# Attention scores by one key block and two heads in one PSUM bank, with rotary queries zero-padded to 128 rows, in a hybrid pooling and latent-attention layer

**Profile.** The page is one execution under the profiler, slowest core; times in us unless marked ns, Lnnn a source line. Parts: engine busy times, 40 slices in busy tenths (PEclk is TensorE's granted clock), DMA queues, the critical chain, the costliest instruction groups (busy, mean ns, idle before and its releaser), DMA issues.

```text
span 355.3 us, 8871 instructions; the slowest of 8 cores (350.6 to 355.3 us)
## 1 busy us (share of the span) xinstructions
PE 328.5 (92%) x2838; PEld 209.9 (59%) x2838; DVE 214.0 (60%) x453; ACT 219.1 (62%) x476; POOL 66.3 (19%) x130
## 2 busy tenths in 40 slices
PE   4999898788899999999999999999999999999990
PEld 2345455757466756675777567856766556755540
DVE  1456566448699489757884777437764356135554
ACT  2697565675565956496749765766655556645624
POOL 2566341012026031012001210012000100001003
PEclk9999999989999999999999999999999999999997
DMA  6999989704765430541054101500041004000033
GB/s 140 205 237 193 208 190 150 150 3 73 174 215 193 150 121 0 165 132 50 0 155 130 60 3 61 180 0 3 2 177 62 2 3 146 33 2 2 1 121 118
DMA packets 11054, 35.58 MB, mean 100 GB/s; under 512 B 1377, under 2 KB 1905, under 8 KB 11010
## 3 DMA queue, kind: packets, MB, share of 16 engines
q1 hardware_dynamic: 8418, 27.41, 24.4%
q0 software_dynamic: 2448, 7.08, 13.4%
q10 hardware_dynamic: 144, 0.52, 0.5%
HBM read 33.70 MB, written 8.39 MB: 118 GB/s over the span
## 4 chain that ended last, share of the span: by engine, by line
PE 81%; DMA 8%; issue 4%; ACT 3%; POOL 2%; DVE 1%; POOLq 0%; ACTq 0%; DVEq 0%
PE bank L496 15%; PE bank L528 13%; PE bank L587 9%; PE bank L612 9%; PE bank L592 6%; PE bank L478 6%; PE bank L420 5%; DMA wag<-w_ag 4%; DMA wpi<-w_pi 3%; PE bank L392 2%; PE bank L449 2%; PE bank L551 1%; PE bank L399 1%; PE bank L408 1%; PE bank L460 1%
## 5 line engine op out<-in xcount | busy, mean ns | idle before, releaser
L727 ACT ACTIVATE pTb<-bank 128x512 bf16<-128x512 f32 x112 | 60.8, 595 | 35.0 <-PE bank L592 34.8
L993 POOL TENSOR_SCALAR stat<-stat 128x1 f32<-128x1 f32 (+1 forms) x31 | 10.6, 343 | 207.3 <-DVE junk L971 140.5
L587 PE MATMUL bank<-qa,keys 128*128 128x256 bf16 (+1 forms) x320 | 45.8, 262 | 1.9 <-ACT pTd L737 0.6
L612 PE MATMUL bank<-Vaug,pTb 128*128 128x129 bf16 x512 | 44.0, 221 | 0.0
L612 PEld LDWEIGHTS bank<-Vaug,pTb 128*128 128x128 bf16 x512 | 32.9, 98 | 11.1 <-issue 5.3
L587 PEld LDWEIGHTS bank<-qa,keys 128*128 128x128 bf16 x320 | 27.4, 97 | 11.8 <-issue 5.7
L478 PE MATMUL bank<-wag,xnT 128*128 128x512 bf16 x128 | 30.1, 379 | 1.8 <-DMA wag<-w_ag 1.7
L420 PE MATMUL bank<-wlat,xnT 128*128 128x448 bf16 x128 | 27.7, 365 | 2.5 <-ACT xnT L657 2.5
L496 PE MATMUL bank<-xnT,wpg 128*128 128x256 bf16 x256 | 29.6, 272 | 0.1
L496 PE MATMUL bank<-xnT,wpi 128*128 128x256 bf16 x256 | 29.5, 273 | 0.0
L938 DVE TENSOR_TENSOR y<-bank,y 128x512 f32<-128x512 f32 x28 | 19.1, 686 | 16.9 <-PE bank L528 15.3
(11 more groups left out here) (125 smaller groups left out, 560.4 us busy)
## 6 DMA issues: line engine op xcount, KB each, us to landing
xt<-x SPq DMA_DIRECT2D x15, 512.0 KB, 7.1
y<-x SPq DMA_DIRECT2D x14, 512.0 KB, 4.4
out<-y SPq DMA_DIRECT2D x14, 512.0 KB, 4.2
rot<-rot_t SPq DMA_DIRECT2D x8, 384.0 KB, 5.4
wo<-w_o POOLq DMA_DIRECT2D x4, 512.0 KB, 11.6
wag<-w_ag POOLq DMA_DIRECT2D x2, 512.0 KB, 11.2
wpg<-w_pg POOLq DMA_DIRECT2D x2, 512.0 KB, 12.0
wpi<-w_pi POOLq DMA_DIRECT2D x2, 512.0 KB, 9.5
```

The source lines that it names most:

```text
L587: e.matmul(s_bank(st, h)[:, cols], lhsT=keys[:, 0, which], rhs=of(qn[h]), start=(k == 0), stop=False, skip_group_check=True)
L612: ins = e.matmul(o_ap(p, hp, h, i, 0, 129), lhsT=pt[:, 256 * k + 128 * i:256 * k + 128 * i + 128], rhs=Vaug[:, 2 * d + k, 2 * hp + h, 0:12 ...
L727: e.activation(out=pt[:, :], in_=s[:, 0:512], func=AF.Exp, scale=SCALE).then_inc(s_ex, 1)
```

**Old kernel.**

| what | before |
|---|---|
| median of 3 runs | 357.55 us (357.39 to 361.18) |
| the profiled execution, its time / span of its slowest core | 356.89 / 355.3 us |
| granted TensorE clock, mean of that core | 0.990 |
| TensorE busy | 328.5 us, 92% |
| VectorE / ScalarE / GpSimd busy | 214.0 / 219.1 / 66.3 us |
| TensorE busy in 0 to 100 us | 84.6 us, clock 0.94 in 70 to 100 us, 1.00 before |
| TensorE busy in 100 to 335 us | 233.0 us, clock 1.00 |
| TensorE busy in 335 to 356 us | 10.8 us |
| exponential of a 128x512 bank (line 727) | 112 of 595 ns |
| matmuls of the scores (lines 587 and 592) | 640 |
| chain that ended last, 100 to 335 us, by line | 528 18.9%, 496 18.3%, 587 13.0%, 612 12.4%, 592 9.0%, 478 8.9% |

**Reference program.**

```python
u = rmsnorm(h, norm_g) @ w_in
pool_in, pool_gate, c_q, c_kv, k_r, attn_gate = jnp.split(u, SPLIT_POINTS, axis=-1)
pool_out = silu(pool_gate) * pool_mixer(pool_in, pool_w, pool_scale)
q = (rmsnorm(c_q, q_norm_g) @ w_q_b).reshape(B, L, 4, 128 + 64)
q_nope, q_rope = q[..., :128], apply_rope(q[..., 128:], cos, sin)
kv = (rmsnorm(c_kv, kv_norm_g) @ w_kv_b).reshape(B, L, 4, 128 + 128)
k_nope, v, k_rope = kv[..., :128], kv[..., 128:], apply_rope(k_r, cos, sin)
s = (q_nope . k_nope + q_rope . k_rope) * 192 ** -0.5      # per head
s = where(chunk_id[k] <= chunk_id[q], s, min)
attn_out = silu(attn_gate) * (softmax(s) @ v)
h = h + concat([pool_out, attn_out]) @ w_out
out = rmsnorm(h, final_norm_g)[:, 16:]
```

**Change tried.**

- A score step is now (p, hp, m): one key block of 128 keys and both heads, in the two halves of one bank. There are 144 steps in place of 72; a step has two matmuls of 512 columns (the last step of each pair of heads has four of 256), one bank and one exponential.
- The rotary queries of the two heads lie in separate halves of a tile of 512 columns, with zeros in the 64 rows of the other head, so that the rotary matmul contracts all 128 rows. GpSimd writes the zeros once, at the start; VectorE writes the rotary queries in two adds of 64 rows where it wrote one of 128.
- `pv` follows its score step by two steps (three at m = 0) in place of one.
- `EARLY`, the shares and the `HOT` matmuls (54, before 60) are written anew; the first two loads of `y` come later in the list.
- At the end the transposes of the last heads come ahead of the last output matmuls, and the sum of the two half sums of squares moves from GpSimd to VectorE.
- `junk` lies in the same memory as `tcs`, and VectorE orders the two by semaphores; two small tiles move too.

```diff
-    return [(p, hp, d) for hp in range(2) for d in range(p + 1)]
+    return [(p, hp, m) for hp in range(2) for m in range(2 * p + 2)]
...
-    "xtr0": 0, "sq0": 0.03, "xtr1": 0.12, "xs0": 0.14, "sq1": 0.19, "xs1": 0.29, "lat0": 0.291, "lat1": 0.3,
-    "cn0": 0.3, "cn1": 0.35, "ctr0": 0.4, "ctr1": 0.53, "v1": 0.62, "v2": 0.67, "v0": 0.74, "qa0": 0.9, "qr0":
-    0.9, "qr1": 0.92, "qa1": 0.98}
+    "xtr0": 0.03, "sq0": 0.08, "sq1": 0.081, "xtr1": 0.17, "lat0": 0.27, "lat1": 0.28, "xs0": 0.32, "cn0": 0.34,
+    "cn1": 0.37, "ctr0": 0.43, "xs1": 0.46, "ctr1": 0.52, "qa1": 0.57, "v1": 0.62, "qa0": 0.67, "v0": 0.72, "v2":
+    0.77, "qr0": 0.92, "qr1": 0.95}
 POOLING = {
-    "pi0": 0.02, "pi1": 0.04, "win0": 0.11, "win1": 0.18, "mean0": 0.18, "win2": 0.38, "win3": 0.58, "mean1":
-    0.67, "pm0": 0.76, "pm1": 0.85}
+    "pi0": 0.03, "pi1": 0.07, "win0": 0.171, "win1": 0.21, "mean0": 0.28, "win2": 0.31, "win3": 0.35, "pm0": 0.48,
+    "mean1": 0.75, "pm1": 0.84}
 PROJECT = {
-    "ot": 0.07, "op00": 0.18, "op01": 0.36, "ssq0": 0.37, "op10": 0.5, "op11": 0.59, "fin0": 0.95, "ssq1": 0.99,
-    "fin1": 0.991}
+    "ot": 0.17, "op00": 0.19, "op01": 0.38, "ssq0": 0.53, "op10": 0.56, "op11": 0.64, "fin0": 0.92, "ssq1": 0.96,
+    "fin1": 0.97}
...
+    xs0 gb1 gb0 sq0 xs1 gb2 sq1 rot0 sq2 xtr0 load0 xs2 cn0 xtr1 lat0 xtr2 xs3 cn1 cn2 sq3 load1 lat1 rot1 lat2
...
+    pg00 xs7 qr11 v20 load6 qr20 qr21 v01 v21 qa20 v11 pg01 sq9 sc000 pim pi00 pi01 xs8 xs9 win00 xtr7 sc001 sc010
...
+    pi11 sc102 pv100 ao01 ctr8 cn8 qa21 sc103 pm00 v30 sc110 ot0 qa30 v31 y pv101 win10 v10 pm01 sc111 load5 qa31
...
+    ("xtr", 0): 6, ("lat", 2): 2, ("wa", 1): 2, ("lat", 1): 2, ("v", 1, 0): 2, ("wa", 0): 10, ("ga", 1, 0): 2,
+    ("ctr", 1): 6, ("xtr", 2): 4, ("ctr", 0): 2, ("lat", 5): 2, ("xtr", 1): 6, ("ga", 0, 1): 2, ("qr", 0, 1): 6}
...
-            if i:
-                ev.append(("pv", steps[i - 1]))
-                if steps[i - 1][2] == p:
-                    ev.append(("ao",) + steps[i - 1][:2])
+
+            due.append(st)
+            while len(due) > (3 if due[0][2] == 0 else 2):
+                ev.append(("pv", due[0]))
+                if due[0][2] == 2 * p + 1:
+                    ev.append(("ao",) + due[0][:2])
+                due.pop(0)
         ev += fill[at:]
-        late = [("pv", steps[-1]), ("ao", p, 1)]
+        late = [("pv", st) for st in due] + [("ao", p, 1)]
...
-    ev += [("lop", 0, 0)] + late + [("lop", 0, 1), ("lop", 1, 0), ("lop", 1, 1), ("lot", 1)]
+    ev += [("lop", 0, 0)] + late + [("lop", 0, 1), ("lop", 1, 0), ("lot", 1), ("lop", 1, 1)]
...
-        qr = [sb("qr%d" % i, (128, 2, 256), BF16) for i in range(AHEAD + 1)]
+        qr = [sb("qr%d" % i, (128, 2, 512), BF16) for i in range(AHEAD + 1)]
...
-        junk = sb("junk", (128, D), BF16)
+        junk = sb("junk", (128, D), BF16, at=tcs_at)
...
-        def s_bank(st, h):
-            return sbank[(2 * step_no[st] + h) % 3]
-
-        def p_of(st, h):
-            return pTb[(2 * step_no[st] + h) % 4]
+        def s_bank(st):
+            return sbank[step_no[st] % 3]
+
+        def p_of(st):
+            return pTb[step_no[st] % 4]
...
-                    p, hp, d = st = ev[1]
+                    p, hp, m = st = ev[1]
                     i = step_no[st]
                     if first(("q", p, hp)):
                         after(("qa", p, hp))
                         e.wait_ge(s_qr, 2 * p + hp + 1)
                     if first("pads"):
                         e.wait_ge(s_kz, 1)
-                    qn = [qa[p % 3][:, hp, h, :] for h in range(2)]
-                    qh = [qr[p % 3][64 * h:64 * h + 64, hp, :] for h in range(2)]
-
-                    parts = [(slice(0, 256), key_block(2 * d), lambda q: q)]
-                    if d < p:
-                        parts.append((slice(256, 512), key_block(2 * d + 1), lambda q: q))
+                        e.wait_ge(s_qz, AHEAD + 1)
+                    if i >= 3:
+                        e.wait_ge(s_ex, i - 2)
+                    elif early[NB + i]:
+                        e.wait_ge(emptied[NB + i], early[NB + i])
+
+                    if m <= 2 * p:
+                        parts = [(slice(0, 512), key_block(m), lambda q: q)]
                     else:
-                        parts.append((slice(256, 384), key_block(2 * p + 1), lambda q: q[:, 128:256]))
-                        parts.append((slice(384, 512), edge(p),
-                                      lambda q: q.rearrange("q (s t) -> q s t", s=2)[:, :, 64:128]))
-                    for h in range(2):
-                        if 2 * i + h >= 3:
-                            e.wait_ge(s_ex, 2 * i + h - 2)
-                        elif early[NB + 2 * i + h]:
-                            e.wait_ge(emptied[NB + 2 * i + h], early[NB + 2 * i + h])
+                        parts = [(slice(0, 256), key_block(m), lambda q: q[:, :, 128:256]),
+                                 (slice(256, 512), edge(p),
+                                  lambda q: q.rearrange("q h (s t) -> q h s t", s=2)[:, :, :, 64:128])]
+
+                    for half, q in ((0, qa[p % 3][:, hp]), (1, qr[p % 3][:, hp].rearrange("q (h t) -> q h t", h=2))):
                         for k, (cols, which, of) in enumerate(parts):
-                            e.matmul(s_bank(st, h)[:, cols], lhsT=keys[:, 0, which], rhs=of(qn[h]), start=(k == 0),
-                                     stop=False, skip_group_check=True)
-
-                    for k, (cols, which, of) in enumerate(parts):
-                        for h in range(2):
-                            ins = e.matmul(s_bank(st, h)[:, cols], lhsT=keys[64 * h:64 * h + 64, 1, which], rhs=of(qh[h]),
-                                           start=False, stop=True, skip_group_check=True)
+                            ins = e.matmul(s_bank(st)[:, cols], lhsT=keys[:, half, which], rhs=of(q),
+                                           start=(half == 0 and k == 0), stop=(half == 1), skip_group_check=True)
                     ins.then_inc(s_sc, 1)
                 elif kind == "pv":
-                    p, hp, d = st = ev[1]
+                    p, hp, m = st = ev[1]
                     if first("ones"):
                         e.wait_ge(s_ones, 3)
-                    if d == p and hp == 0:
+                    if m == 2 * p and hp == 0:
                         for k in range(3):
                             after(("v", p, k))
+                    e.wait_ge(s_ex, step_no[st] + 1)
+                    pt = p_of(st)
                     for h in range(2):
                         hd = head_no(p, hp, h)
-                        if d == 0 and hd >= 2:
+                        if m == 0 and hd >= 2:
                             e.wait_ge(s_ao, 2 * (hd - 1))
-                        elif d == 0 and early[6 + h]:
+                        elif m == 0 and early[6 + h]:
                             e.wait_ge(emptied[6 + h], early[6 + h])
-                        e.wait_ge(s_ex, 2 * step_no[st] + h + 1)
-                        pt = p_of(st, h)
-                        for k in range(2 if d < p else 1):
+                        if m <= 2 * p:
                             for i in range(2):
                                 ins = e.matmul(o_ap(p, hp, h, i, 0, 129),
-                                               lhsT=pt[:, 256 * k + 128 * i:256 * k + 128 * i + 128],
-                                               rhs=Vaug[:, 2 * d + k, 2 * hp + h, 0:129],
-                                               start=(d == 0 and k == 0 and i == 0), stop=False, skip_group_check=True)
-                        if d == p:
-                            e.matmul(o_ap(p, hp, h, 1, 0, 129), lhsT=pt[:, 256:384],
-                                     rhs=Vaug[:, 2 * p + 1, 2 * hp + h, 0:129], start=False, stop=False,
-                                     skip_group_check=True)
+                                               lhsT=pt[:, 256 * h + 128 * i:256 * h + 128 * i + 128],
+                                               rhs=Vaug[:, m, 2 * hp + h, 0:129],
+                                               start=(m == 0 and i == 0), stop=False, skip_group_check=True)
+                        else:
+                            e.matmul(o_ap(p, hp, h, 1, 0, 129), lhsT=pt[:, 128 * h:128 * h + 128],
+                                     rhs=Vaug[:, m, 2 * hp + h, 0:129], start=False, stop=False, skip_group_check=True)
                             for i in range(2):
                                 ins = e.matmul(o_ap(p, hp, h, i, 0, 129), lhsT=pTd[edge_no[st] % 2][:, h, i, :],
                                                rhs=Vedge[:, p % 3, 2 * hp + h, 0:129], start=False, stop=True,
                                                skip_group_check=True)
-                        ins.then_inc(s_pv, 1)
+                    ins.then_inc(s_pv, 1)
...
+                    if i >= 4:
+                        e.wait_ge(s_pv, i - 3)
+                    s, pt = s_bank(st), p_of(st)
```

(117 more changed lines are left out.)

**Forecast.** TensorE was taken to set the time from 100 us to the end of attention. From 357.5 us, 5.0 for bank waits, 1.0 for the end and 0.5 for the early phase came off: 351.0 us, range 346.5 to 356.0.

**Effect.** New time over old: 0.970, so faster.

The changed kernel takes 347.62 us (median of 4 runs, 347.07 to 349.34) beside 358.47 us of the kernel before on the same chip: ratio 0.970, 95% interval 0.965 to 0.976, or 10.8 us faster by the medians. The profiled execution took 348.16 us, with a span of 346.5 us on its slowest core, where before had 356.89 and 355.3 us: 8.7 us apart.

What follows compares the result with a forecast made beforehand.

Steps and rivals of the forecast that it cites:

- pauses at the score banks: Attention score steps: second head's bank comes late, 0.28 us lost in 18 of 72 steps; removing this gains 5.0 us.
- the end: Run's end: last heads' copy hidden under output matmuls, GpSimd's 0.61 us sum shortened on VectorE; about 1.0 us gained together.
- the early phase: 15 us of idle TensorE, much behind weight loads; new order and fewer zero matmuls: 0.5 us gain, 2 us either way.
- Padding for nothing: Rotary score matmuls: zero-padding doubles the columns and pays by the lost switch, about 0.11 us; by itself worth nothing.
- The way to a slower kernel: Attention steps: exponentials fall behind at gate evictions, 0.1 us in each of 100 steps, plus poorer early order: 362 us; chance 0.09.

**Why the prediction was right in sign and range, and wrong about where the gain lies.**

The forecast was 351.0 us in 346.5 to 356.0, faster with 0.75; measured were 347.6 us. Of its 6.5 us, 5.0 were pauses at the score banks, 1.0 the end and 0.5 the early phase. In the traces of the two kernels, as means over the cores, the early phase gives 5.1 us, the attention steps 2.6 and the end 1.1.

**The main cause: the new order of the first 110 us.** `EARLY` orders the work up to the pooling gates of p = 2, the first matmuls on `wpg` for that pair of tiles. With the changed kernel's steps and end and the old early list (with its zero matmuls and the old place of the first loads of `y`), the kernel took 354.4 us in place of 347.6, and all but 0.6 us of what the traces show of it lay before the gates of p = 2 (109.8 us, with the new list 104.2). The forecast counted 0.5 us, since it put much of the 15 us in which TensorE idles there down to weight loads. Up to 62 us that is mostly so, and nothing changes: TensorE idles 9.0 us before and 8.8 us after, and on the slowest core before 6.4 us of it wait for transfers. The rest is what the order moves: from 62 us to p = 2 TensorE idles 5.5 us before and 1.1 us after (means of the cores). In the changed kernel the old order from the meta tokens' pooling input on, at some 62 us, cost 4.8 us up to p = 2, and the old order ahead of it 1.2 us.

**Its largest part that was tried alone: switches of ScalarE between silu and exp.** ScalarE loads its function table at each switch, 1.28 us. ScalarE before, where the worst wait arises (start, us, line, what, idle before; `sgp` is the gate, `xnT` the transposed tile), with TensorE's side of it:

```profile
68.60 1.28 ACT L716 ACT_TABLE_LOAD   x1 [1.13 <-PE bank L496]
69.89 0.60 ACT L716 ACTIVATE sgp<-bank 128x512 f32<-128x512 f32 x1
70.39 1.02 ACT L657 ACTIVATE xnT<-bank 128x1024 bf16<-128x1024 bf16 x1
```

```profile
71.55 3.02 PE L420 MATMUL bank<-wlat,xnT 128*128 128x448 bf16 x8 [2.14 <-ACT xnT L657]
```

A pooling gate (silu) was written between exponentials and just ahead of a transposed tile. TensorE's transposes of the tile end at 69.41 us and the copy begins at 70.39, behind the load and the gate. Without the load the gate would have ended ahead of the transposes, by an estimate from these rows (68.60 + 0.60 us), so about 1.0 us of the 2.14 us wait is the load's and the rest the copy itself. The next eight matmuls take 3.02 us where the same eight take 1.67 elsewhere, at the lower level of the clock (granted 0.53 in 71.5 to 74.6 us). The kernel with the old list has 20 such loads in the run, the one with the new list 16. What TensorE waited for from 60 us to the gates of p = 2 (us in total, times, longest), before:

```profile
PE bank L420 <- ACT xnT L657: 2.1, 1, 2.1
PE bank L392 <- ACT sgp L716: 0.8, 1, 0.8
PE bank L486 <- DMA wpi<-w_pi: 0.7, 1, 0.7
PE bank L587 <- ACT pTd L737: 0.6, 1, 0.6
PE bank L506 <- ACT pin L707: 0.6, 1, 0.6
PE bank L449 <- ACT Vaug L689: 0.4, 1, 0.4
...
```

and after, the whole answer:

```profile
PE bank L536 <- issue: 0.2, 1, 0.2
```

That the place of the gates costs this time was shown in the kernel before: with two of its gate events moved next to their partners, so that 16 loads are left, and nothing else changed, it ran 2.4 us faster (ratio 0.993, interval 0.991 to 0.995) and reached the gates of p = 2 2.8 us sooner; the wait for the transposed tile fell from 2.1 to 1.1 us, as the estimate for the load has it, and the eight matmuls behind it took 1.67 us. The move takes the gates' own 0.60 us and their 16 matmuls each to another place as well, and no run separates that from the loads. Nor does the number of loads tell the time: the two kernels with half of the list old both have 18 and reach p = 2 3.6 us apart. The other 2.3 us up to p = 2 are the finer order; they were not split further. The Trainium skill (ScalarE: Activation LUTs, "What ACT_TABLE_LOAD costs") gives 1283 ns for the load and adds about 1380 ns of drain for every switch of set. The load agrees with the 1.28 us here; the drain does not show, as the next activation starts at 69.89 us, at the end of a load that began at 68.60.

Rivals that fell: the first loads of `y`, 1 MB, put back at their old place in the changed kernel left the ratio at 0.970 and cost 0.7 us up to p = 2, and in the kernel before one score step and one value product put into the 2.1 us wait only moved it to the next tile (ratio 1.002, interval 0.998 to 1.006).

**Padding for nothing: the exchange was right, its neighbours were missed.** The forecast held that 0.10 us more of rotary columns pay for 0.11 us of lost switch. Alone in the kernel before, padding does just that in the chain (0.44 us for four rotary matmuls, 0.45 for the value product behind them, in place of 0.33 and 0.56) and still the kernel lost 3.9 us (ratio 1.011, interval 1.006 to 1.016). The scores end later by the columns while the exponential waits for them, so the pauses between the two heads grow, from 3.7 to 5.5 us. And VectorE writes the padded queries in two adds of 0.42 us each in place of one of 0.43 us; TensorE waits 0.5 us for the copy behind them ahead of the gates of p = 3 and again of p = 4, and p = 2 and 3 last 1.8 us longer together. That kernel also has the new memory layout (`junk` over `tcs`), whose share was not measured apart. The forecast put the whole switch behind the rotary matmuls, and it lies on both sides of them. TensorE's trace of one score step, before and then with padding alone (start us, us, what):

```profile
274.41 0.60 PE L587 MATMUL bank<-qa,keys 128*128 128x256 bf16 x4
274.94 0.39 PE L592 MATMUL bank<-qr,keys 64*128 64x256 bf16 x4
275.27 0.63 PE L612 MATMUL bank<-Vaug,pTb 128*128 128x129 bf16 x8
```

```profile
276.10 0.60 PE L591 MATMUL bank<-qa,keys 128*128 128x256 bf16 x4
276.53 0.60 PE L596 MATMUL bank<-qr,keys 128*128 128x256 bf16 x4
276.97 0.62 PE L616 MATMUL bank<-Vaug,pTb 128*128 128x129 bf16 x8
```

From the first latent matmul to the first rotary one it is 0.53 us and with padding 0.43: 0.10 us go into the switch to 64 rows. The packed rotary matmuls start in pairs 0.12 us apart, so of the 0.33 us to the value product about 0.24 are the two pairs and 0.09 the switch back. Packing saves 0.2 us of columns a step and pays them for two switches, which is why the exchange comes out even. The switch itself is real: the Trainium skill (TensorEngine Tiling (Array Packing), "Key Properties") says that changing the tiling mode drains TensorE. The trace agrees, with these 0.10 and 0.09 us. The Trainium skill (TensorEngine Tiling (Array Packing), "Gotcha 1: PSUM Pressure") adds that row tiles can't write one bank at the same time; no run here shows it.

**The waits for the bank: right mechanism, term too large.** The forecast took 18 of 72 steps with a pause of 0.28 us between the heads, 5.0 us. One bank for a step and two heads does remove the pauses, but the kernel before has only 3.7 us of them from p = 2 on: 17 steps are late, all but one at p = 6 and 7, and six of them by 0.06 to 0.17 us instead of 0.28. The new steps in the old order, with the old early list and the old end, gain just this at p = 6 and 7 (1.7 and 2.0 us) and lose 1.7 us at p = 2 and 3, where TensorE again waits for VectorE ahead of the pooling gates (1.0 us of it in the trace): 2.0 us net in the trace, 3.0 us by the ratio (0.992, interval 0.988 to 0.996). In the changed kernel p = 6 takes 37.0 us in place of 38.7, while p = 2 to 4 take 0.4 to 0.5 us longer each. A second pair of kernels, both with padding and the old order, with two banks a step and with one, differs by 6.0 us behind the gates of p = 2; that is more than the 3.7, since padding had lengthened the pauses first. This second step widens the matmuls from 256 to 512 columns along with the banks.

**The end: right.** The copy hidden and the sum moved give 1.1 us in the trace when tried alone (44.4 us from the gates of p = 7 to the last matmul and 9.6 us behind it, in place of 45.0 and 10.1), though the timing could not resolve it (ratio 0.998, interval 0.993 to 1.003).

**The way to a slower kernel did not open.** The forecast gave a slower kernel a chance of 0.09, if the exponentials fell behind. At 0.60 us each they keep up with 0.66 us of TensorE work a step: the chain between 270 and 274 us of the changed kernel has no pause.

So the result is inside the range partly by luck: an early gain of ten times the counted one made up for a net gain of the steps that was 2.4 to 3 us smaller than forecast.

**What to carry to other kernels.**

When a change rewrites the order of events, cost the order by itself: list the waits of the bounding engine in the phase that isn't dense, and look at what stands ahead of each awaited copy on its engine. On ScalarE count the alternations of functions in the written order; a gate put beside its partner saves two loads of 1.28 us, and at a point where TensorE waits the time comes back, with the clock on top. Two kernels with the same number of loads were 3.6 us apart at the end of the early list, so look at the place as well as the count. Widening matmuls in place of packing them is only free where nobody waits for their end, so judge it together with the number of banks, and add what the other engines pay to write the wider operand.

**What the runs showed of the hardware.**

- Eight matmuls of 448 columns behind 2.1 us of idle TensorE took 3.02 us, and 1.67 us behind 0.7 and behind 1.1 us of idle; after the longer wait the granted clock was 0.53, the lower of its two levels, 1.2 GHz.
- Going from 128-row to 64-row matmuls cost 0.10 us and going back 0.09 us. In the chain the way back shows in whatever follows, be it value products (0.56 in place of 0.45 us) or the output projection (1.83 in place of 1.73 us).
- A switch of ScalarE between silu and exp cost the 1.28 us of its table load and hardly more: in the kernel with the one wait filled an activation ends at 74.93 us, the load runs from 74.94 to 76.22, and the next activation starts at 76.24.
- An add on VectorE over 64 partitions takes as long as one over 128 (0.42 and 0.43 us for 256 elements each).
